# Two-layer transformer with a mixture of experts: refills in halves, and one scatter moved

**Profile.** The page is one execution under the profiler, slowest core; times in us unless marked ns, Lnnn a source line. Parts: engine busy times, 40 slices in busy tenths (PEclk is TensorE's granted clock), DMA queues, the critical chain, the costliest instruction groups (busy, mean ns, idle before and its releaser), DMA issues.

```text
span 776.3 us, 8690 instructions
## 1 busy us (share of the span) xinstructions
PE 722.5 (93%) x3206; PEld 360.3 (46%) x3206; DVE 231.5 (30%) x787; ACT 151.0 (19%) x409; POOL 39.9 (5%) x53
## 2 busy tenths in 40 slices
PE   7998998999999988987998999999899999988985
PEld 4447645433333333334887966645433333332331
DVE  0247536321111110104001479735421101100104
ACT  0227601211101110100101168602211101100100
POOL 1200000000000000002200034100000000000000
PEclk9999999999999999998999999999999999999998
DMA  8993056499999999989944050054499999999991
GB/s 325 412 370 111 1 217 259 174 429 430 425 426 431 426 428 425 430 351 393 371 154 173 12 206 2 1 217 174 174 430 424 431 425 431 426 430 425 428 400 58
DMA packets 26684, 237.84 MB, mean 306 GB/s; under 512 B 2289, under 2 KB 4641, under 8 KB 13969
## 3 DMA queue, kind: packets, MB, share of 16 engines
q1 hardware_dynamic: 25344, 232.86, 73.3%
q0 software_dynamic: 1296, 4.40, 1.5%
HBM read 236.20 MB, written 1.05 MB: 306 GB/s over the span
## 4 chain that ended last, share of the span: by engine, by line
PE 71%; DMA 16%; DVE 9%; issue 2%; ACT 1%; DVEq 0%; SPq 0%; ACTq 0%
PE bank L851 33%; DMA weight_slots<-in_moe_w 16%; PE bank L1042 7%; PE bank L757 7%; PE bank L868 5%; PE bank L985 4%; PE bank L953 3%; DVE work L1376 2%; DVE work L1794 2%; PE bank L810 1%; PE bank L1060 1%; PE bank L1079 1%; PE bank L1115 1%; PE bank L735 1%; DVE x_tok L1408 1%
## 5 line engine op out<-in xcount | busy, mean ns | idle before, releaser
L851 PE MATMUL bank<-weight_slots,work 128*64 128x512 f32 x1056 | 298.9, 600 | 7.9 <-DMA weight_slots<-in_moe_w 7.7
L851 PE MATMUL bank<-work 128*64 128x512 f32 x480 | 172.2, 601 | 11.6 <-DMA weight_slots<-in_moe_w 10.5
L851 PEld LDWEIGHTS bank<-weight_slots,work 128*64 128x64 f32 x1056 | 96.1, 138 | 155.5 <-issue 155.5
L1183 ACT ACTIVATE work<-bank 128x512 f32<-128x512 f32 (+6 forms) x120 | 53.7, 474 | 278.5 <-PE bank L900 159.5
L851 PEld LDWEIGHTS bank<-work 128*64 128x64 f32 x480 | 52.6, 138 | 86.6 <-issue 85.0
L1600 DVE TENSOR_TENSOR work<-work,bank 128x512 f32<-128x512 f32 x16 | 11.0, 688 | 225.3 <-PE bank L851 225.3
L868 PE MATMUL bank<-work 128*128 128x512 f32 x128 | 61.5, 606 | 0.0
L757 PE MATMUL bank<-weight_slots,work 128*128 128x512 f32 x128 | 59.0, 601 | 0.0
L1042 PE MATMUL bank<-xT,weight_slots 128*128 128x256 f32 x256 | 55.8, 379 | 0.0
L1042 PEld LDWEIGHTS bank<-xT,weight_slots 128*128 128x128 f32 x256 | 48.6, 190 | 6.6
L1248 ACT ACTIVATE work<-bank 128x512 f32<-128x512 f32 x16 | 9.6, 597 | 139.3 <-PE bank L851 139.3
(11 more groups left out here) (185 smaller groups left out, 609.2 us busy)
## 6 DMA issues: line engine op xcount, KB each, us to landing
weight_slots<-in_moe_w SPq DMA_DIRECT2D x66, 2048.0 KB, 23.0
work<-in_moe_w SPq DMA_DIRECT2D x30, 2048.0 KB, 23.8
weight_slots<-in_nsa_w_in SPq DMA_DIRECT2D x4, 2048.0 KB, 18.3
weight_slots<-in_mla_w_o SPq DMA_DIRECT2D x2, 2048.0 KB, 32.0
weight_slots<-in_nsa_w_o SPq DMA_DIRECT2D x2, 2048.0 KB, 10.6
weight_slots<-in_mla_w_kvb SPq DMA_DIRECT2D x1, 2048.0 KB, 19.5
work<-in_ln POOLq DMA_DIRECT2D x4, 512.0 KB, 11.1
work<-in_ln SPq DMA_DIRECT2D x4, 512.0 KB, 4.8
```

The lines of the kernel that those rows point to most:

```text
L851: ins = pe.matmul(out[CAP * x:CAP * (x + 1), :], src(x, k), ws[x][:, k, cols], start=(k == 0), stop=(k == chunks - 1))
L1183: return act.activation(out, in_, ACT.Copy)
```

**Starting point.**

- time, median of 3 runs: 779.85 us (776.97 to 780.07)
- profiled execution: 778.45 us, span 776.3 us
- TensorE busy: 722.5 us (93%)
- VectorE busy: 231.5 us (30%)
- ScalarE busy: 151.0 us (19%)
- expert products (L851), share of the chain that ended last: 33%
- landing of expert weights, share of the same chain: 16%

**Task.**

```python
for i in range(2):                        # 256 tokens, D = 1024
    y = mla_mixer(x, ...) if i == 0 else nsa_mixer(x, ...)
    x = layer_norm(alpha * x + y)
    y = hier_moe(x, ...)                  # 16 experts, each token goes to 2
    x = layer_norm(alpha * x + y)

# hier_moe; gate is zero but for the two chosen experts of a token
for e in range(16):
    hid = silu(xt @ w1[e]) * (xt @ w3[e])     # 1024 -> 512
    y = y + gate[:, e:e + 1] * (hid @ w2[e])  # 512 -> 1024
```

**Patch.** Three things change, in both layers. The two tiles that go into the slots of the first pair's w1 (the second w3 tile and the first w2 tile of pair 1) are loaded as two halves of rows each: both first halves once the first pair's h1 has used its first four of eight row chunks, both second halves once h1 is complete. The two w2 tiles of the last pair are loaded as column halves: both first halves, which w2_0 waits for, and then both second halves. And in the last pair, the scatter of the pair before is put between h1 and h3; before, its halves stood behind h3 and behind the transposes.

```diff
+FIRST_PRODUCTS = tuple(f"h1.{l}.0" for l in range(DEPTH))
...
+            if last.get(s, "") in FIRST_PRODUCTS:
+                self.half_freed_by[name] = last[s]
+                self.count[s] += 1
+                self.at[name] = (s, self.count[s])
...
+                def half_tile(tile, h):
+                    p, w, what, x = tile
+                    name = f"{what}.{l}.{p}.{x}"
+                    s = slots.at[name][0]
+                    cols = slice(h * SLOT // 2, (h + 1) * SLOT // 2)
+                    sp.dma_start(slot_view(s)[:, :, cols], at_expert(w, e0 + 2 * p + x)[:, :, cols]).then_inc(slot_loaded[s], 16)
...
+                    if (p, w, what, x) == halved[0]:
+                        sp.wait_ge(first_rows_used, l + 1)
+                        for t in halved:
+                            half_tile(t, 0)
+                        filled(sp, f"h1.{l}.0")
+                        for t in halved:
+                            half_tile(t, 1)
+                    if name in slots.half_freed_by:
+                        continue
...
+                    if what == "w2" and p == PAIRS - 1:
+                        free(name)
+                        sp.dma_start(slot_view(s, D, KF)[:, :, 0:NB], w2_cols[e0 + 2 * p + x][:, :, 0:NB]).then_inc(
+                            last_w2_loaded[x], 16)
+                    else:
+                        load(name, slot_view(s), at_expert(w, e0 + 2 * p + x))
+                for x in range(2):
+                    s = slots.at[f"w2.{l}.{PAIRS - 1}.{x}"][0]
+                    sp.dma_start(slot_view(s, D, KF)[:, :, NB:D], w2_cols[e0 + 2 * (PAIRS - 1) + x][:, :, NB:D]).then_inc(
+                        slot_loaded[s], 16)
...
+                        if name.startswith(f"w2.{l}.{PAIRS - 1}") and cols.start == 0:
+                            pe.wait_ge(last_w2_loaded[x], 16 * (l + 1))
+                        else:
+                            loaded(pe, name)
...
+                        if parts and k == chunks // 2 - 1:
+                            ins.then_inc(first_rows_used, 1)
...
+                    last = p == PAIRS - 1
+                    if last:
+                        for half in range(2):
+                            scatter(p - 1, half)
                     may_fill(pe, h3)
                     fill(two_experts(bk(h3), inputs, [f"w3.{l}.{p}.{x}" for x in range(2)], KD, FF, slice(0, FF)), h3)
-                    if p:
+                    if p and not last:
                         scatter(p - 1, 0)
...
-                    if p:
+                    if p and not last:
                         scatter(p - 1, 1)
```

More of the change, by code:

```diff
@@ L230, in __init__ @@
         self.count = [0] * (OWN + EXTRA)
-        self.at, self.freed_by, last = {}, {}, {}
+        self.at, self.freed_by, self.half_freed_by, last = {}, {}, {}, {}
         def put(name, s, done):
@@ L244, in mixture @@
             for s in EXPERT_RING[l][4:6] + EXPERT_RING[l][8:]:
-                last[s] = None
+                last.pop(s, None)
             ring = itertools.cycle(EXPERT_RING[l])
@@ L443, in build @@
         phi_loaded = sem("phi_loaded")
+        first_rows_used = sem("first_pair_first_rows_used")
+        last_w2_loaded = [sem(f"last_w2_{x}_first_columns_loaded") for x in range(2)]
         rms_loaded, router_loaded = sem("rms_loaded"), sem("router_loaded")
@@ L527, in build @@
         w2 = a["moe_w2"].rearrange("e (p c) n -> e p (c n)", c=KF)
+        w2_cols = a["moe_w2"].rearrange("e (p c) n -> e p c n", c=KF)
         def slot_view(s, cols=SLOT, chunks=1, off=0):
@@ L610, in experts @@
                 seen = set()
[L611 to L622, removed]
+                tiles = [(p, w, what, x) for p in range(PAIRS) for w, what in ((w1, "w1"), (w3, "w3"), (w2, "w2")) for x in range(2)]
@@ new lines, in experts @@
+                halved = [t for t in tiles if f"{t[2]}.{l}.{t[0]}.{t[3]}" in slots.half_freed_by]
+                def half_tile(tile, h):
[4 more added lines that the diff above has]
+                    sp.dma_start(slot_view(s)[:, :, cols], at_expert(w, e0 + 2 * p + x)[:, :, cols]).then_inc(slot_loaded[s], 16)
+                for p, w, what, x in tiles:
+                    name = f"{what}.{l}.{p}.{x}"
+                    s = slots.at[name][0]
+                    if (p, w, what, x) == halved[0]:
[7 more added lines that the diff above has]
+                        continue
+                    if s == attended and s not in seen:
+                        for i in (H // 2 - 2, H // 2 - 1):
+                            drained(sp, f"{('mla', 'nsa')[l]}_o{i}")
+                    if s == normalized and s not in seen:
+                        normed(sp, 2 * l, NT - 1)
+                    seen.add(s)
+                    if what == "w2" and p == PAIRS - 1:
[4 more added lines that the diff above has]
+                        load(name, slot_view(s), at_expert(w, e0 + 2 * p + x))
@@ L842, in two_experts @@
                 def two_experts(out, src, names, chunks, cols_all, cols, parts=()):
-                    for name in names:
-                        loaded(pe, name)
+                    for x, name in enumerate(names):
+                        if name.startswith(f"w2.{l}.{PAIRS - 1}") and cols.start == 0:
+                            pe.wait_ge(last_w2_loaded[x], 16 * (l + 1))
+                        else:
+                            loaded(pe, name)
                     ws = [view(name, cols_all, chunks) for name in names]
@@ L882, in experts @@
                                      () if p else first_pair_ready), h1)
+                    last = p == PAIRS - 1
+                    if last:
+                        for half in range(2):
+                            scatter(p - 1, half)
                     may_fill(pe, h3)
                     fill(two_experts(bk(h3), inputs, [f"w3.{l}.{p}.{x}" for x in range(2)], KD, FF, slice(0, FF)), h3)
-                    if p:
+                    if p and not last:
                         scatter(p - 1, 0)
-                    else:
+                    elif not p:
                         pe.wait_ge(over_ready, l + 1)
```

**Estimate beforehand.** The prediction took the weight stream to bound both mixtures. Savings of 5.7 us in layer 0 and 4.1 us in layer 1 summed to 9.8 us, for a forecast of 770.3 us, between 766.8 and 775.0.

**Effect.** Change in run time: -0.89%.

| | before | after |
|---|---|---|
| median (5 runs each) | 779.85 us (776.97 to 780.27) | 772.06 us (770.74 to 773.02) |
| profiled span | 776.3 us | 768.5 us |
| layer 0, start of the first up-projection to end of the last scatter | 215.45 us | 211.68 us |
| layer 1, the same | 213.34 us | 210.96 us |
| end of layer 0's last scatter to layer 1's first up-projection | 196.09 us | 194.92 us |

The recorded ratio of after to before is 0.9911, 95% interval [0.9896, 0.9926]: 0.9% faster, or 6.9 us (5.8 to 8.1). The medians alone stand 7.8 us apart (0.9900), inside the same interval. The stretches are worked out from the chain: in layer 0 of after, 349.91 + 2.79 - 141.02 = 211.68. Between the profiled executions the two mixtures give 3.77 + 2.38 = 6.15 us of the 7.8 us; 1.17 us lie between the mixtures and 0.5 us ahead of the first one, in code that the change doesn't touch.

The account below looks back on a forecast made before the run.

Parts of the forecast that it names:

- The column halves: Last down matrices, each layer: almost no gain; loaded whole they would land about 340.9 us, just before being wanted at 341.5.
- The bound: Both mixtures: the weight stream limits, 29.3 us for six tiles against 25.1 us of TensorE for a pair of experts.
- The lead of the stream: First refills, each layer: stream starts 3.5 us earlier, perhaps 0.3 us is lost, every later landing comes 3.2 us earlier.
- its 0.3 us: Next refill, which needs the gate product done at 155.4 us: perhaps 0.3 us of the earlier start is lost again.
- The scatter put ahead: Before the last gate product: the 3.6 us scatter fills idle time; 5.7 us saved in layer 0, 4.1 in layer 1.
- a start 2.3 us earlier: Last gate product of layer 0: start moves from 334.4 to about 332.1 us, 2.3 us earlier.
- 1.4 us from the clock: Last gate product of layer 0: runs at the full clock, 7.0 us instead of 8.44, saving 1.4 us.
- 1.95 us from the gap behind: Behind the last gate product: scatter leaves the 4.32 us gap, VectorE's wait keeps 2.37 us, so 1.95 us saved per layer.
- The 2.1: Last gate product of layer 1, with 2.35 us of idle time before it: 2.1 us saved, the clock already full.
- The total: Whole kernel: 9.8 us saved over both layers, time 770.3 us, between 766.8 and 775.0.

**Why the prediction was right, and where it missed.**

**What made the kernel faster.** Two parts of nearly equal size, measured singly: the row halves alone took the kernel from 779.49 to 776.12 us (ratio 0.9956), the scatter alone to 775.52 us (0.9944), and in the traces they take 3.1 us each out of the two mixtures, 6.15 us together. The row halves let the last gate product's weights land earlier; the scatter fills the wait for them and leaves a shorter gap behind that product, 2.37 us instead of 4.32. The whole change took 779.85 to 772.06 us, ratio 0.9911 [0.9896, 0.9926]. The column halves bring nothing that can be seen: without them the kernel took 772.88 us, ratio 0.9912.

**The bound, right.** The prediction took the stream of weights as the bound in the mixtures (29.3 us of loading for a pair against 25.1 us of TensorE). In before the gate products of the last two pairs of layer 0, which both wait for weights, start at 305.04 and 334.40 us, 29.4 us apart. With the row halves alone the last gate products started 1.77 and 1.65 us earlier in their layers, each at the landing of its weights.

**The lead of the stream, the step that failed.** By lead is meant how much earlier than before the same bytes have been moved, counted from the layer's first up-projection. The prediction let the 3.5 us of earlier start lose perhaps 0.3 us at the first gate product and carried 3.2 us to the end of the layer. The start did move by 3.44 us, but 30 us into the layer 1.8 us of lead were left in layer 0 and 2.2 in layer 1, and 180 us into it they were still 2.0 and 2.2. The last up-projection of layer 0 began only 1.41 us earlier. The cause: only the two slots of the first up-projection come free earlier. The next four tiles go into slots that the first gate and down products release, at unchanged times (the second release is issued 23.40 us after the up-projection's start, before 23.41), and the early stream all but runs out of issued work at both: the rate falls to 328 and 336 GB/s from some 427. The first release takes 1.0 us of the lead in layer 0 and 0.8 in layer 1, the second 0.6 and 0.3. With the first halves loaded after six of the eight row chunks instead of four, the stream started only 1.7 us early, its rate had no dip, 1.6 us of lead were left at 30 us, and the kernel took 772.54 us against 772.06: so these two releases and not the loading in halves are the cap. The prediction had looked at the first release, but its 0.3 us leaves no room for the time between an issue and its bytes, and it didn't count the second.

**The scatter put ahead, right in mechanism.** Both halves of the scatter now stand between the last pair's up-projection and its gate product. Predicted for layer 0 were a start 2.3 us earlier, 1.4 us from the clock and 1.95 us from the gap behind; measured 0.49, 1.40 and 1.95. For layer 1 the start was to move by 2.1 us and moved by 0.45, and the 1.95 us came. (The 2.1 is a slip: 3.2 us of lead less the 1.25 us by which the scatter exceeds the 2.35 us of idle time are 1.95.) So the starts, which hang on the lead, carry nearly the whole miss of the mixtures, 3.46 us of the 3.65 between 9.8 us predicted and 6.15 us measured. The clock came out alike wherever the scatter stood ahead: the last gate product took 7.04 us in both layers of all four profiles with it, and 8.44, 7.09, 8.78 and 7.09 us in the two without. The scatter also holds the product up, as the prediction had counted: with the row halves alone it begins 191.11 and 190.47 us after its layer's first up-projection, with the scatter too 192.39 and 191.67. In layer 1 this takes back 1.2 of the 1.95 us, so the move is worth 2.3 to 2.6 us in layer 0 and 0.5 to 0.7 us in layer 1.

**The column halves, right.** The last two down matrices were loaded as column halves, which was to bring almost nothing; the last down-projection waits for VectorE's copy with them and without them, 0.56 to 0.57 us either way. The margin was wider than forecast: the whole matrices were there some 2 us ahead of the product, not 0.6. They cost the stream a tenth of its rate while they load (384 to 388 GB/s against 418 to 434 with whole tiles), in bytes that nobody waits for. The page "DMA: Bandwidth & Descriptors" of the Trainium skill, section "Why small descriptors are slow (HBM only)", gives each packet a fixed overhead of about 3 cycles beside one for every 32 bytes; for pieces of 2 KB that is an estimate of 4.5%. The trace has the direction and about twice the size (9%), and the measurement decides.

**The total.** 770.3 us was predicted and 772.06 measured. The sum of 9.8 us taken from 779.85 gives 770.05; the prediction doesn't say where the other 0.25 us went. That the forecast lies this near is in part luck. The miss on the mixtures, 3.65 us, was made smaller by 1.17 us between the mixtures and 0.5 us ahead of the first that the forecast had not counted, and they are not shown to belong to the change. Ahead of the first mixture the profiles of all six kernels differ by 1.75 us (it starts between 141.02 and 142.77 us, latest with the scatter alone, which changes nothing there). Between the mixtures they differ with the granted clock: 194.8 to 194.9 us in the profiles of the change, of the row halves alone and of the kernel without column halves, where the clock was at 0.5 for 7 to 10 us in sum, and 195.6 to 196.1 us in those of the later start, of before and of the scatter alone, where it was there for some 13.6 us (from windows of 1 us). What decides the clock there stays open. The profile of the change was also the fastest of its five executions (770.74 us, mean granted clock 0.988 against 0.982 to 0.983). Over all executions the gain is 6.9 us (5.8 to 8.1), and the 6.15 us of the mixtures lie inside that interval.

**What to carry to other kernels.**

In a ring of buffers fed by a saturated stream, an earlier start is worth only what the next releases allow: follow the stream to each release behind the one that is moved, and compare the time when its issued work runs out with that of the release. Here the rate held where the next issue came 2.9 us or more before that, and dipped where it came 1.4 to 2.7 us before. Work that is ready and doesn't depend on the awaited load belongs in front of the wait, but its worth is the idle time it fills plus what it uncovers behind, and here 2.4 of the 4.3 us behind it stayed, as VectorE's steps and the transposes between them came into view. A piece that is longer than the idle time holds up what follows: the scatter of 3.63 us in front of waits of 2.35 to 2.72 us. Whether one half of it ahead would do better was not run. Split the last loads only if something waits for their first part.

**What the runs showed of the hardware.**

The same idle time of TensorE was followed by both clocks. The timeline of before has 2.72 us of idle time ahead of a gate product that took the usual 7.09 us,

```profile
305.04 7.09 PE L851 MATMUL bank<-weight_slots,work 128*64 128x512 f32 x32 [2.72 <-DMA weight_slots<-in_moe_w]
```

and one pair later, at 334.40 us, the same 2.72 us ahead of a gate product of 8.44 us. A window in it has a granted clock of 0.50, the lower of the two levels (1.2 of 2.4 GHz):

```profile
334.00:336.00 2.00, 1.60 (x4) 0.59 (x6) 0.00 (x0) 0.00 (x0) 0.00 (x0) 0.50 0.98 418
```

The two layers of after show both cases too:

```profile
303.11 7.09 PE L888 MATMUL bank<-weight_slots,work 128*64 128x512 f32 x32 [2.70 <-DMA weight_slots<-in_moe_w]
...
708.78 8.68 PE L888 MATMUL bank<-weight_slots,work 128*64 128x512 f32 x32 [2.70 <-DMA weight_slots<-in_moe_w]
```

So the 1.4 us that the filled idle time saved in layer 0 are there in these traces, and yet are no fixed price of such an idle time: it is in part luck that the low clock fell on the last gate product of layer 0 and not on that of layer 1. The page "TensorE: Matmul & The Clock Gate" of the Trainium skill, section Part 1: The HAM clock gate (the "warmup" mystery), says that the chip's look at TensorE's activity runs free of the kernel; by that rule, where an idle stretch falls counts beside its length. These rows are consistent with it and don't show it by themselves.
